# Second attention and differential layer: another order of norms, turnings and half output products

## The chip, the cores and the metric

One core of a Trainium2 chip runs the kernel; the other seven are idle. The metric is device time in microseconds of one execution, as the median of the runs.

## The reference

Two blocks of two layers each, on 256 tokens of width 1024, all in fp32. Each layer has a modulated norm, a mixer and a feed-forward part:

```
h = modulate(rmsnorm(x, g), shift, scale)      # layers 0 and 1: the first block
o = attention(q, k, v)                         # 0: stick-breaking, 1: forgetting (16 heads of 64)
x = x + gate * rmsnorm(o @ w_o, g_post)
...                                            # feed-forward with a short convolution, w_down
a  = rmsnorm(h) * (1 + sc1) + sh1              # layer 2: differential attention (8 heads of 2 x 64)
ac = rmsnorm(ctx) * (1 + csc1) + csh1          # 256 context tokens are keys and values too
p  = softmax(q k^T / 8) per map; w = p[0] - lam * p[1]
y  = (rmsnorm(w @ v) * subln * (1 - lam_init)) @ w_o
h  = h + g1 * y; h = h + g2 * swiglu(...)      # layer 3: short convolution as mixer
```

The forgetting attention of layer 1 adds the summed log forget gates to the scores ahead of a causal softmax. Layer 1 is the "second attention" of the title, layer 2 the differential layer.

## The kernel before, in words

Every fp32 product is made of three products of rounded parts: left high times weight high, left high times weight low, left low times weight high. ScalarE (ACT) rounds each half chunk of weights to its high part (`hi`, L1228), VectorE (DVE) subtracts it to get the low part (`lo`, L1735), TensorE uses both. Weights come in loads of 1 MB into four raw buffers; six split halves are held at once, and `hi` of a half waits until TensorE has ended the half six before it. The SP queue issues the loads in a fixed list, each when the buffer of the fourth load before it is free. Modulation vectors are made on VectorE, a row block at a time (`mod_step`, L1762), at places in its program that a plan fixes.

There is no planner at run time: each engine's program is written out in order, engines wait on semaphore counts, and so an instruction that waits holds everything behind it on its engine.

An output product (`token_parts`, L740 to L744) is cut into parts (k, t): k is one of eight weight halves (128 features), t one of two tiles of 128 tokens, with six matmuls of 512 columns, three for each column half c. A part (k, t, c) is a half product with three. The products of a tile and column half sum in one bank; when the last of a bank is done, the boundary's norms may start on it.

Second attention (layer 1). `tensor_causal` makes q and k of four groups j, two weight halves each, and between them calls `tensor_forgetting(step)`, as ScalarE and VectorE call their own functions of the same step. At step s: TensorE multiplies the values of heads s-4 and s-5 (L961, odd heads only), turns (transposes) the weights of head s-3 (L1054), and makes the scores of heads s and s+1 (L1069, even s). ScalarE copies out the values of s-4 (L1485, L1487), copies the turned weights of s-3 (L1536) and takes the exponential of s-1 (L1541, L1543). VectorE subtracts the output's low part (`vector_out`, L2050), norms head s-2 (L2100 to L2103), and takes masked scores and maximum of head s (L2113); then comes the plan's modulation product. Between steps 10 and 11 it has one `lo`. From step 13 TensorE also makes two parts of the output product in each step.

The boundary (`tensor_boundary`, `scalar_boundary`, `vector_boundary`) takes the output through gate and norms: squares (L1283) and roots on ScalarE, gated product (L1834), sum (L1843, L1846) and scaling (L1853) on VectorE, turnings on TensorE (L760), with 30 or 18 filling turnings (L772) between those of tile 0 and of tile 1.

Differential layer (layer 2). `tensor_differential` goes through 30 slots u; the first 20 have a projection unit each (`tensor_unit`, L1117 to L1119: four quarters of two features). The first unit is woven with the boundary: its quarters wait for tile 0's features, and `by_tile_second` turns tile 1. Slots 8 to 27 work on heads by position u-8: scores (L1178) of a position, turning (L1197) of the one before, values (L1188) of the one before that. `parts` says how many parts of the output product stand in a slot. `tensor_out(i)` (L1163) turns the outputs of two heads; ScalarE (L1634) and VectorE (L2208) then make their high and low parts, which (2i, 0) waits for.

The lines that the change touches are L827 to L835 (order of the output parts), L1075 (`parts`), L1127 (place of `by_tile_second`), L2000 to L2006 (`lo` between steps), and L2094 (place of `vector_out`).

Of the kernel before, what the change touches and what calls it, by code (L numbers as in the profile page):

```python
# [226 lines left out]
def build(nc, A, out):  # L227
# [3 lines left out]
    with stack:  # L231
# [561 lines left out]
        def tensor_program():  # L793
            pe.wait_ge(s_mem, 1)
            pe.wait_ge(s_cin[0], 16)
            for i in range(2):
                m = pe.matmul(bank(i), ones[0:1, :], first_row[:, 512 * i:512 * i + 512], start=True, stop=True)
            m.then_inc(s_crow0, 1)
            pe.wait_ge(s_const, 1)
            for t in range(2):  # L800
                if t == 0:
                    pe.wait_ge(s_row, ROW[0, "xn0"])
                else:
                    pe.wait_ge(s_xn1, 1)
                for k in range(KT):
                    m = pe.transpose(start_tile(k)[:, P * t:P * t + P], xn[:, t, P * k:P * k + P], ident[:, :])
                m.then_inc(s_tr, 1)
            for l in range(LAYERS):
                def o_ready(k, t):
                    if t == 0 and l < 2:  # L810
                        pe.wait_ge(s_ol, 8 * l + k + 1)
                    elif t == 0 and k % 2 == 0:
                        pe.wait_ge(s_ol, 16 + 4 * (l - 2) + k // 2 + 1)
                    if k == 0 and l == 0:

                        pe.wait_ge(s_w, 16 if t else 10)
                    if (k, t) == (0, 0) and l == 1:

                        pe.wait_ge(s_max, 24)
                        pe.wait_ge(s_w, H + 9)  # L820
                    if k == 0 and l == 2:

                        pe.wait_ge(s_ol, 16 + 2)
                    if k == 0 and l == 3:
                        pe.wait_ge(s_row, ROW[6, "b11"])

                order = token_order(KT, [1, 1, 1, 1] if l == 2 else [1, 1, 2])  # L827
                if l == 0:

                    order = [(k, 0) for k in range(6)] + [(k, 1) for k in range(4)] + \  # L830
                        [(k, 0, c) for c in range(2) for k in (6, 7)] + [(k, 1, c) for c in range(2) for k in range(4, 8)]
                elif l == 1:

                    order = [(k, t) for k in range(4) for t in range(2)] + [(4, 0), (5, 0)] + \
                        [(k, 0, c) for c in range(2) for k in (6, 7)] + [(k, 1, c) for c in range(2) for k in range(4, 8)]  # L835
                wo = token_parts(range(HALF["wo", l, 0], HALF["wo", l, 0] + KT), KT, order, oH, oL, o_ready)
                if l < 2:
                    tensor_causal(l, wo)
                elif l == 2:
                    tensor_differential(wo)  # L840
                else:
                    tensor_short_conv()
                for _ in wo:
                    pass
                tensor_boundary(2 * l + 1)
                for j in range(11):
                    if l in PARTED:
                        if j >= 2:
                            pe.wait_ge(s_usum, parted_count(l, j - 2) + 1)
                        if j == 0:  # L850
                            parted_boundary(HALF["gate", l, j, 0], parted_bank(j, 0), 2 * l + 1)
                        else:
                            parted_product(HALF["gate", l, j, 0], parted_bank(j, 0))
                        if j > 0:
                            pe.wait_ge(s_gsum, parted_count(l, j - 1) + 1)
                        parted_product(HALF["up", l, j, 0], parted_bank(j, 1))
                        continue
                    if j > 0:
                        pe.wait_ge(s_gconv, 2 * (11 * l + j))
                    if j == 0:  # L860
                        boundary_product(HALF["gate", l, j, 0], 4, 2 * l + 1)
                    else:
                        feature_product(HALF["gate", l, j, 0], 4)
                    if j > 0:
                        pe.wait_ge(s_mul, 11 * l + j)
                    feature_product(HALF["up", l, j, 0], 7)

                def a_ready(k, t):
                    if t == 0 and k % 2 == 0:
                        pe.wait_ge(s_al, 11 * l + k // 2 + 1)  # L870
                    if k == 0:
                        pe.wait_ge(s_row, ROW[2 * l + 1, "b11"])
                    if k == 0 and l in PARTED:
                        pe.wait_ge(s_gsum if t else s_usum, parted_count(l, 10 if t else 9) + 1)

                if l != 1:
                    gate_row(l, 5)
                token_product(range(HALF["down", l, 0], HALF["down", l, 0] + FT), FT, token_order(FT, [1] * 9 + [2], 1 if l < 2 else 2), aH, aL, a_ready)
                if l < 2:
                    by_tile_begin(2 * l + 2)  # L880
                elif l == 2:
                    tensor_boundary(6)
# [189 lines left out]
                            m.then_inc(s_sc, 1)  # L1072

        def tensor_differential(wo):
            parts = {20: 1, 21: 1, 22: 1, 23: 1, 24: 1, 25: 2, 26: 1, 27: 2, 28: 2}  # L1075
            for u in range(SLOTS):
                if u < len(UNIT_LIST):
                    tensor_unit(u)
                for _ in range(parts.get(u, 0)):
                    next(wo)  # L1080
                if u == 1:
                    gate_row(2, 2)
                if u == 2:
                    tensor_ctx()
                if 0 <= u - 2 < len(UNIT_LIST) and UNIT_LIST[u - 2] in QKU:
                    tensor_turn(*UNIT_LIST[u - 2])
                if u == 19:
                    tensor_out(0)
                    tensor_out(1)
                if u == 26:  # L1090
                    tensor_out(2)
                tensor_diff_position(u - 8)
                if u == 29:
                    tensor_out(3)

        def tensor_unit(u):

            g, t = UNIT_LIST[u]
            tt, o = t % 2, bank(unit_bank(u))
            sH, sL = (hH, hL) if t < 2 else (oH, oL)  # L1100
            if u == 0:
                pe.wait_ge(s_row, ROW[4, "b01"])
            if u >= 2:
                pe.wait_ge(s_dev, u - 1)
            for i in range(4):
                n = HALF["d", g, i // 2, i % 2]
                if t == 0:
                    pe.wait_ge(s_lo, n + 1)
                if g == 0:
                    pe.wait_ge(s_hl, HL[4, t, i])  # L1110
                if (g, t, i) in ((1, 2, 0), (1, 3, 0)):
                    pe.wait_ge(s_cl, 2 * tt + 2)
                wh, wl = (w.rearrange("p (k n) -> p k n", k=2) for w in split_weights(n))
                for j in range(2):
                    k = 2 * i + j
                    left, low = sH[:, k, P * tt:P * tt + P], sL[:, k, P * tt:P * tt + P]
                    pe.matmul(o, left, wh[:, j, :], start=(k == 0), stop=False)  # L1117
                    pe.matmul(o, left, wl[:, j, :], start=False, stop=False)  # L1118
                    m = pe.matmul(o, low, wh[:, j, :], start=False, stop=(k == KT - 1))  # L1119
                if t == UNITS[g] - 1:  # L1120
                    m.then_inc(s_half, 1)
                elif i == 3:
                    m.then_inc(s_tile, 1)
                if (u, i) == (0, 0):
                    transposes(4, 0, 2, 3)
                if (u, i) == (0, 3):
                    by_tile_second(4)  # L1127

        def tensor_ctx():
# [847 lines left out]
        def vector_causal(l):  # L1977
# [20 lines left out]
            at = 0  # L1998
            for j in range(1 - l, 4):
                for n in range(2):  # L2000
                    lo(1)
                    if j > 0:
                        step(at)
                    lo(1)
                    if j > 0:
                        step(at + 1)  # L2006
# [82 lines left out]
            lo(2)  # L2089

        def vector_forgetting(step):
            h = step - 4
            if 0 <= h < H:
                vector_out(1, h)  # L2094
            h = step - 2
            if 0 <= h < H:
                p = zs[h % 4]
# [7 lines left out]
            if h < H:  # L2105
# [6 lines left out]
                for i, cs in enumerate((slice(0, 128), slice(128, 384))):  # L2112
                    dve.tensor_tensor_reduce(out=p[:, cs], in0=z[:, cs], in1=y[:, cs], op0=ALU.add, op1=ALU.min, scale=-1.0,  # L2113
                                             scalar=-NEG, accum_out=forget_stat(h, i)).then_inc(s_max, 1)
            head_mods(1, step)

        def vector_differential():
# [360 lines left out]
```

## Time and profile before

| | |
|---|---|
| median of 3 runs | 1357.39 us (1357.38 to 1366.14) |
| profiled execution | 1360.33 us, its span 1359.1 us |
| mean granted TensorE clock | 0.997 |
| busy: TensorE, weight loads, VectorE, ScalarE | 96%, 84%, 79%, 57% of the span |
| DMA | 319.45 MB, mean 235 GB/s |

The profiled execution is one run with the hardware profiler on; its span runs from the first to the last instruction. Positions in us are from the span's start. Matmuls overlap in the trace, so a row's duration is longer than its distance to the next row. PEclk is the granted clock as a share of full speed.

### The profile page before, as it was taken

How to read it: one execution, taken by the hardware profiler on the slowest of the kernel's cores; microseconds unless marked ns; L12 is line 12 of the kernel's file. 1: busy time of each engine (PE TensorE's matmuls, PEld its weight loads, DVE VectorE, ACT ScalarE, POOL GpSimd, SP SyncE). 2: the span in 40 equal slices, each digit the busy share in tenths (PEclk: the TensorE clock that was granted, in tenths of full speed). 3: DMA queues.
4: the chain of work that ended last, by engine and by line, in shares of the span. 5: the costliest groups of instructions: out<-in, count | busy, mean ns of one | idle time of the engine just before them, and what ended most of it. 6: DMA issues, size and time to landing. Idle time of an engine off the chain costs nothing.

```text
span 1359.1 us, 20885 instructions
## 1 busy us (share of the span) xinstructions
PE 1308.8 (96%) x8142; PEld 1141.2 (84%) x8142; DVE 1079.4 (79%) x1691; ACT 768.9 (57%) x1330; POOL 45.3 (3%) x74
## 2 busy tenths in 40 slices
PE   6999999999999899999989999899999899999998
PEld 5898899998798699997777786688888799888887
DVE  6887888887868788789887886798887887877753
ACT  5755845453756575554574666775543644755541
POOL 0022000000024000000000000000000000000000
PEclk9999999999999899999999999999999999999999
DMA  9966577779577544667834433178788576357550
GB/s 381 358 259 230 178 303 283 266 290 370 194 292 277 182 156 166 255 256 274 339 125 155 171 121 128 63 265 312 290 295 337 219 268 263 136 189 295 222 206 34
DMA packets 46613, 319.45 MB, mean 235 GB/s; under 512 B 5217, under 2 KB 5809, under 8 KB 9522
## 3 DMA queue, kind: packets, MB, share of 16 engines
q1 hardware_dynamic: 46514, 318.11, 61.7%
q8 instruction: 65, 1.06, 0.3%
q14 instruction: 34, 0.28, 0.1%
HBM read 316.99 MB, written 1.10 MB: 234 GB/s over the span
## 4 chain that ended last, share of the span: by engine, by line
PE 65%; DVE 16%; DMA 8%; ACT 6%; issue 4%; SPq 0%; ACTq 0%; DVEq 0%
PE mat L667 10%; PE mat L702 6%; PE mat L704 6%; PE mat L703 6%; DVE wlo L1735 6%; PE mat L740 6%; PE mat L742 6%; PE mat L744 6%; PE mat L666 5%; DMA raw<-in_down 4%; ACT whi L1228 3%; DVE raw L1762 3%; PE mat L1117 2%; PE mat L1119 2%; PE mat L1118 2%
## 5 line engine op out<-in xcount | busy, mean ns | idle before, releaser
L1735 DVE TENSOR_TENSOR wlo<-raw,whi 128x1024 fp32r<-128x1024 f32 x393 | 476.5, 1224 | 147.2 <-ACT whi L1228 145.4
L1228 ACT ACTIVATE whi<-raw 128x1024 fp32r<-128x1024 f32 x393 | 406.0, 1052 | 202.6 <-DMA raw<-in_down 79.1
L702 PE MATMUL mat<-hHL,whi 128*128 128x256 f32 x1080 | 308.7, 286 | 3.1 <-DVE tmp L2285 2.9
L703 PE MATMUL mat<-hHL,whi 128*128 128x256 f32 x1080 | 306.0, 283 | 0.0
L704 PE MATMUL mat<-hHL,wlo 128*128 128x256 f32 x1080 | 305.9, 283 | 0.0
L1762 DVE SCALAR_TENSOR_TENSOR raw<-raw,cB 128x1024 f32<-128x1024 f32 x180 | 218.2, 1222 | 9.9 <-ACT cB L1366 5.9
L667 PE MATMUL mat<-hHL,whi 128*128 128x512 f32 x616 | 219.6, 396 | 0.0
L702 PEld LDWEIGHTS mat<-hHL,whi 128*128 128x128 f32 x1080 | 207.3, 192 | 7.9 <-DVE tmp L2285 4.5
L703 PEld LDWEIGHTS mat<-hHL,whi 128*128 128x128 f32 x1080 | 207.4, 192 | 0.1
L704 PEld LDWEIGHTS mat<-hHL,wlo 128*128 128x128 f32 x1080 | 207.4, 192 | 0.0
L666 PE MATMUL mat<-hHL,wlo 128*128 128x256 f32 x616 | 172.2, 280 | 0.3
L667 PEld LDWEIGHTS mat<-hHL,whi 128*128 128x128 f32 x616 | 115.7, 188 | 23.7
L666 PEld LDWEIGHTS mat<-hHL,wlo 128*128 128x128 f32 x616 | 116.3, 189 | 4.9 <-DVE hHL L1819 0.9
L740 PE MATMUL mat<-whi,aHL 128*128 128x512 f32 x352 | 113.8, 393 | 4.8 <-DVE wlo L1735 4.7
L742 PE MATMUL mat<-wlo,aHL 128*128 128x512 f32 x352 | 112.5, 390 | 0.0
L744 PE MATMUL mat<-whi,aHL 128*128 128x512 f32 x352 | 112.5, 390 | 0.0
L740 PEld LDWEIGHTS mat<-whi,aHL 128*128 128x128 f32 x352 | 65.6, 188 | 22.1 <-DVE wlo L1735 8.8
L744 PEld LDWEIGHTS mat<-whi,aHL 128*128 128x128 f32 x352 | 66.1, 188 | 13.9
L742 PEld LDWEIGHTS mat<-wlo,aHL 128*128 128x128 f32 x352 | 66.1, 188 | 13.5
L1723 ACT ACTIVATE aHL<-tmp 128x512 fp32r<-128x512 f32 x22 | 13.9, 632 | 66.8 <-DVE tmp L2304 66.8
L740 PE MATMUL mat<-whi,oHL 128*128 128x512 f32 x128 | 46.0, 411 | 3.9 <-DVE oHL L2208 2.1
L742 PE MATMUL mat<-wlo,oHL 128*128 128x512 f32 x128 | 43.9, 394 | 0.0
(241 smaller groups left out, 1890.7 us busy)
## 6 DMA issues: line engine op xcount, KB each, us to landing
raw<-in_mod SPq DMA_DIRECT2D x89, 1024.0 KB, 5.5
raw<-in_qkv SPq DMA_DIRECT2D x46, 1024.0 KB, 6.9
raw<-in_gate SPq DMA_DIRECT2D x44, 1024.0 KB, 5.4
raw<-in_up SPq DMA_DIRECT2D x44, 1024.0 KB, 5.0
raw<-in_down SPq DMA_DIRECT2D x44, 1024.0 KB, 6.0
raw<-in_wo SPq DMA_DIRECT2D x16, 1024.0 KB, 6.1
begin<-in_mod SPq DMA_DIRECT2D x6, 1024.0 KB, 15.4
gtb<-gates SPq DMA_DIRECT2D x8, 512.0 KB, 7.3
```

The lines of the kernel that those rows point to most:

```text
L666: pe.matmul(o[:, 0:256], wl, hH[:, k, :], start=False, stop=False)
L667: return pe.matmul(o, wh, both_parts(k), start=False, stop=(k == KT - 1))
L702: pe.matmul(o, wh[:, k, :], hH[:, k, :], start=(k == 0), stop=False)
L703: pe.matmul(o, wh[:, k, :], hL[:, k, :], start=False, stop=False)
L704: m = pe.matmul(o, wl[:, k, :], hH[:, k, :], start=False, stop=(k == KT - 1))
L740: pe.matmul(bank(2 * t + c), left, wh[:, 512 * c:512 * c + 512], start=(k == 0), stop=False)
L742: pe.matmul(bank(2 * t + c), left, wl[:, 512 * c:512 * c + 512], start=False, stop=False)
L744: m = pe.matmul(bank(2 * t + c), low, wh[:, 512 * c:512 * c + 512], start=False, stop=(k == nk - 1))
L1117: pe.matmul(o, left, wh[:, j, :], start=(k == 0), stop=False)
L1228: act.activation(whi[:, n % NSPL, :], raw[:, f % NRAW, 1024 * h:1024 * h + 1024], ACT.Copy).then_inc(s_hi, 1)
L1735: dve.tensor_tensor(out=wlo[:, n % NSPL, :], in0=raw[:, f % NRAW, 1024 * h:1024 * h + 1024], in1=whi[:, n % NSPL, :].bitcast(f32), op=ALU. ...
L1762: dve.scalar_tensor_tensor(out=src if last else prod[:, :], in0=src, scalar=1.0, in1=cB[:, c, :], op0=ALU.mult, op1=ALU.mult, accum_out=mo ...
```

## The change

Six edits, no work added or taken away. In the second attention, the last output parts stand in another order, VectorE's output subtraction goes behind norm and maximum of a step, and the `lo` between steps 10 and 11 goes behind step 11. In the differential layer, the output parts (4, 1) and (5, 1) are cut into halves and stand among the last parts, one part is moved from slot 25 on, with slots 26 and 27 taking the next ones and slot 28 one instead of two, and tile 1 is turned behind the third quarter of unit 0 instead of the fourth.

```diff
--- before.py
+++ after.py
@@ -824,7 +824,7 @@
                     if k == 0 and l == 3:
                         pe.wait_ge(s_row, ROW[6, "b11"])
 
-                order = token_order(KT, [1, 1, 1, 1] if l == 2 else [1, 1, 2])
+                order = token_order(KT, [1, 1, 2])
                 if l == 0:
 
                     order = [(k, 0) for k in range(6)] + [(k, 1) for k in range(4)] + \
@@ -832,7 +832,12 @@
                 elif l == 1:
 
                     order = [(k, t) for k in range(4) for t in range(2)] + [(4, 0), (5, 0)] + \
-                        [(k, 0, c) for c in range(2) for k in (6, 7)] + [(k, 1, c) for c in range(2) for k in range(4, 8)]
+                        [(6, 0, 0), (6, 0, 1), (4, 1, 0), (5, 1, 0), (7, 0, 0), (7, 0, 1), (6, 1, 0), (7, 1, 0)] + \
+                        [(k, 1, 1) for k in range(4, 8)]
+                elif l == 2:
+                    order = [(k, t) for k in range(4) for t in range(2)] + [(4, 0), (5, 0)] + \
+                        [(4, 1, 0), (5, 1, 0)] + [(k, 0, c) for c in range(2) for k in (6, 7)] + \
+                        [(6, 1, 0), (7, 1, 0)] + [(k, 1, 1) for k in range(4, 8)]
                 wo = token_parts(range(HALF["wo", l, 0], HALF["wo", l, 0] + KT), KT, order, oH, oL, o_ready)
                 if l < 2:
                     tensor_causal(l, wo)
@@ -1072,7 +1077,7 @@
                             m.then_inc(s_sc, 1)
 
         def tensor_differential(wo):
-            parts = {20: 1, 21: 1, 22: 1, 23: 1, 24: 1, 25: 2, 26: 1, 27: 2, 28: 2}
+            parts = {20: 1, 21: 1, 22: 1, 23: 1, 24: 1, 25: 1, 26: 1, 27: 2, 28: 1}
             for u in range(SLOTS):
                 if u < len(UNIT_LIST):
                     tensor_unit(u)
@@ -1123,7 +1128,7 @@
                     m.then_inc(s_tile, 1)
                 if (u, i) == (0, 0):
                     transposes(4, 0, 2, 3)
-                if (u, i) == (0, 3):
+                if (u, i) == (0, 2):
                     by_tile_second(4)
 
         def tensor_ctx():
@@ -2001,6 +2006,11 @@
                     lo(1)
                     if j > 0:
                         step(at)
+                    if (l, j, n) == (1, 3, 1):
+                        step(at + 1)
+                        lo(1)
+                        at += 2
+                        continue
                     lo(1)
                     if j > 0:
                         step(at + 1)
@@ -2089,9 +2099,6 @@
             lo(2)
 
         def vector_forgetting(step):
-            h = step - 4
-            if 0 <= h < H:
-                vector_out(1, h)
             h = step - 2
             if 0 <= h < H:
                 p = zs[h % 4]
@@ -2112,6 +2119,9 @@
                 for i, cs in enumerate((slice(0, 128), slice(128, 384))):
                     dve.tensor_tensor_reduce(out=p[:, cs], in0=z[:, cs], in1=y[:, cs], op0=ALU.add, op1=ALU.min, scale=-1.0,
                                              scalar=-NEG, accum_out=forget_stat(h, i)).then_inc(s_max, 1)
+            h = step - 4
+            if 0 <= h < H:
+                vector_out(1, h)
             head_mods(1, step)
 
         def vector_differential():
```

## Rows read from the trace of the kernel before

**Rows 1.** The page's first part: busy time, share of the span and instructions of each engine.

```profile
PE 1308.8 (96%) x8142; PEld 1141.2 (84%) x8142; DVE 1079.4 (79%) x1691; ACT 768.9 (57%) x1330; POOL 45.3 (3%) x74
```

**Rows 2.** Waits of SP's queue: us in total, times, longest.

```profile
SPq L580 <- DVE wlo L1735: 838.5, 174, 28.6
```

**Rows 3.** TensorE's timeline, second attention: start, us, engine, line, operation, operands, count, idle before.

```profile
440.35 0.55 PE L1054 MATMUL mat<-ident,att 128*128 128x128 f32 x3
443.50 0.90 PE L1054 MATMUL mat<-ident,att 128*128 128x128 f32 x3 [2.60 <-DVE att L2103]
...
451.97 0.93 PE L1069 MATMUL mat<-att 64*128 64x128 f32 x8
```

**Rows 4.** Stretch, length, busy of PE, PEld, DVE, ACT, POOL; granted clock; DMA share, GB/s.

```profile
442.50:443.00 0.50, 0.00 (x0) 0.00 (x0) 0.46 (x3) 0.50 (x4) 0.00 (x0) 0.77 0.00 0
...
449.50:450.00 0.50, 0.50 (x4) 0.42 (x3) 0.50 (x5) 0.19 (x2) 0.00 (x0) 0.91 0.01 0
...
468.00:478.00 10.00, 8.30 (x46) 6.80 (x46) 6.16 (x9) 7.52 (x21) 0.00 (x0) 1.00 0.59 211
```

**Rows 5.** VectorE's timeline of that place.

```profile
439.07 1.22 DVE L1762 SCALAR_TENSOR_TENSOR raw<-raw,cB 128x1024 f32<-128x1024 f32 x1
...
441.22 1.23 DVE L1735 TENSOR_TENSOR wlo<-raw,whi 128x1024 fp32r<-128x1024 f32 x1 [0.93 <-ACT whi L1228]
...
443.10 0.35 DVE L2103 TENSOR_SCALAR att<-att,st 128x256 f32<-128x256 f32 x1
```

**Rows 6.** ScalarE's timeline of that place.

```profile
441.82 0.47 ACT L1536 ACTIVATE att<-mat 128x384 f32<-128x384 f32 x1
...
442.57 0.49 ACT L1543 ACTIVATE att<-att,st 128x256 f32<-128x256 f32 x1
```

**Rows 7.** TensorE's timeline, end of the second attention's output product.

```profile
467.96 0.88 PE L961 MATMUL mat<-att 128*64 128x128 f32 x12
470.54 0.47 PE L740 MATMUL mat<-whi,oHL 128*128 128x512 f32 x1 [1.70 <-DVE oHL L2050]
...
477.91 0.39 PE L744 MATMUL mat<-whi,oHL 128*128 128x512 f32 x1
```

**Rows 8.** ScalarE's timeline, squares of the boundary behind it.

```profile
472.89 0.60 ACT L1283 ACTIVATE xn<-mat 128x512 f32<-128x512 f32 x1 [0.37 <-PE mat L744]
...
478.34 0.60 ACT L1283 ACTIVATE xn<-mat 128x512 f32<-128x512 f32 x1
```

**Rows 9.** The page's costliest groups: matmuls and weight loads of one line.

```profile
L740 PE MATMUL mat<-whi,aHL 128*128 128x512 f32 x352 | 113.8, 393 | 4.8 <-DVE wlo L1735 4.7
...
L740 PEld LDWEIGHTS mat<-whi,aHL 128*128 128x128 f32 x352 | 65.6, 188 | 22.1 <-DVE wlo L1735 8.8
```

**Rows 10.** TensorE's timeline, start of the differential layer.

```profile
687.67 1.03 PE L760 MATMUL mat<-ident,xn 128*128 128x128 f32 x8
690.08 0.51 PE L1117 MATMUL mat<-whi,hHL 128*128 128x512 f32 x1 [1.37 <-DVE hHL L1819]
```

**Rows 11.** VectorE's timeline of that place.

```profile
686.19 0.88 DVE L1853 TENSOR_SCALAR xn<-x,st 128x512 f32<-128x512 f32 x2 [1.15 <-ACT st L1295]
...
688.75 0.73 DVE L1808 TENSOR_SCALAR tmp<-mat,modc 128x128 f32<-128x128 f32 x2 [0.39 <-PE mat L760]
```

**Rows 12.** TensorE's timeline, end of the differential layer.

```profile
857.57 0.63 PE L1163 MATMUL mat<-ident,cB 128*128 128x128 f32 x4
...
863.33 1.05 PE L1188 MATMUL mat<-att,tmp 128*128 128x128 f32 x8
...
866.96 0.60 PE L1163 MATMUL mat<-ident,cB 128*128 128x128 f32 x4
869.06 0.47 PE L740 MATMUL mat<-whi,oHL 128*128 128x512 f32 x1 [1.50 <-DVE oHL L2208]
```

**Rows 13.** VectorE's timeline of that place.

```profile
855.26 1.28 DVE L2216 TENSOR_REDUCE st<-mat 128x1 f32<-128x512 f32 x2
...
875.74 0.69 DVE L1834 TENSOR_TENSOR xn<-mat,gtb 128x512 f32<-128x512 f32 x1
```

## The prediction

> **What bounds the kernel now.** I read the page first. TensorE is busy for 96% of the span [rows 1], so a gain can come only from the few places where it stands still or runs slowly; the list of waits of TensorE's queue says where those are, and the timelines of TensorE, VectorE (DVE) and ScalarE (ACT) around each say why. The DMA queue's own waits come next: it waits 838.5 us for VectorE to free a buffer [rows 2], so loads follow the consumption, and what is won early should be carried through.
>
> The largest stall inside a layer is in the second attention. TensorE ends the turning (transposes) of head 8 at 440.9, stands 2.60 us, and turns head 9 at 443.50 [rows 3]. The granted clock falls from the higher of its two levels (2.4 GHz) to the lower (1.2) within the stretch 442.5 to 443.0 (mean 0.77, so at about 442.77) and is back in the stretch 449.5 to 450.0 (0.91, so at about 449.55) [rows 4]. Between 443.50 and 449.55 TensorE therefore worked 6.05 us at half speed: 3.0 us lost, beside the 2.60 us. The stretch 468 to 478, which holds another stand, kept 1.00 [rows 4].
>
> **Second attention: the split moved behind step 11, output behind the norms.** Before: VectorE ends the modulation product of step 10 at 440.3, waits for ScalarE's high part, makes the low part of output weight half 5 (1.23 us from 441.22), subtracts the output of heads 6/7, and only then norms head 9, whose last part starts at 443.10 and ends at 443.45 [rows 5]. The norm (reciprocal and two scalings, some 0.75 us together) needs nothing that is late, so it would start at 440.3 and end at 441.05: head 9 is turned at 441.1 and the 2.60 us shrink to 0.2. What is late next is twofold. The values of head 9 need ScalarE's copy of the turned head, which stands behind the exponential of head 10 (442.57 plus 0.49) and takes 0.47 [rows 6]: 443.5. TensorE, with 0.55 us of turning and 0.93 us of scores [rows 3], is there at 442.5 and waits 1.0. The turning of head 10 needs its norm, and the split is now queued ahead of that: norm 9 until 441.05, maximum 0.65, the subtraction (its ScalarE copy is ready at 441.9) until 442.3, product 1.22, split 1.15, norm 0.75, so 445.4. TensorE, after 0.88 us of values [rows 7], is there at 444.4 and waits 1.0 again. Then 0.3 us of turning and twelve output matmuls of 0.23 us bring head 11's turning to 448.6 and the next scores to 449.0, which stood at 451.97 [rows 3]: **2.95 us less**. The split delays the load behind it on SP's queue (issued after its buffer is free) by some 2.3 us; its user, output half 6, is first split five steps later. The eight outputs moved behind norms cost nothing elsewhere: their readers are output products several steps later. Bounds: nothing gained, if the clock falls again (3.0 back), and 5.6 if neither new wait came. I take 2.95, since each duration in it is that of a neighbouring row and neither new wait comes near the one that let the clock fall.
>
> **Second attention: order of the last half products.** Before, after the values of heads 14/15 (467.96 plus 0.88) TensorE stands 1.70 us for the output of the last heads [rows 7]. Eleven half products follow; 33 matmuls start between 470.54 and 477.91, so a matmul takes 0.23 and a half product 0.69. In the new order three half products (2.07) stand in the stall and the product ends at 476.4 instead of 478.15. But its two columns of tile 0, which start the norms, finish at 471.6 and 472.4 instead of 471.4 and 472.8: ScalarE's second square, at 472.89, comes 0.2 earlier, and the fourth, which waited for the very end at 478.34 [rows 8], comes 0.36 earlier, being then bound by ScalarE's own order of squares and roots. The chain behind it sets the boundary. So of 1.7 us **0.36 are kept**; the rest becomes a new wait of about 1.3 us ahead of the first turnings. Bounds 0 and 1.7; the near row is ScalarE's.
>
> **Splitting whole output products in two.** The matmuls are the same in number, and each of the 352 of the listed form already has its own weight load of 188 ns, which overlaps [rows 9]. I cost it at nothing. The Trainium skill, TensorE: Matmul & The Clock Gate, in "Step-by-step: what each phase is for", says that a weight load is decoupled so that one load serves many matmuls; by that rule halves of the differential layer's two newly split products would need up to six loads more, 1.1 us at this row's 188 ns. The trace disagrees here, since whole products have one load for each matmul too.
>
> **Differential layer, start.** Before, the fourth quarter of unit 0 runs, then tile 1 is turned at 687.67, and unit 1 starts at 690.08 after a wait of 1.37 [rows 10]. The scaled rows start at 686.19 and take 0.88 [rows 11], so behind the third quarter (over at 686.3) the turnings can run from 686.7 to 687.6, a microsecond earlier, and the fourth quarter covers the wait. VectorE then is held by a split until 688.3, starts its pair at 688.3 instead of 688.75 [rows 11], and unit 1 starts at about 689.6: **0.48 us less**, bounds 0 and 1.0.
>
> **Differential layer, end.** One product is moved from slot 25 on and one half of two products behind the last turning. The scores of the last head start 1.45 us earlier, but VectorE's split stays ahead of their maximum, which remains at 855.26 [rows 13]; so the turning of output 2 stays at 857.57, now with a stand of about 1.6 us ahead of it instead of an output product. Then (3,1) fills a short wait ahead of (4,0), (4,1) is gone, and the last values start at 862.5 instead of 863.33 [rows 12]. The last output's norm follows 0.8 earlier, and its turning, at 866.96 behind (5,1), goes to 865.4. ScalarE's and VectorE's splits of the next weights then stand ahead of the copies, so (6,0,0) comes at 867.9 instead of 869.06, with two half products inside the wait. Ten instead of eight half products remain: the product ends at 874.8, against 874.6. The norms' chain on VectorE starts 1.15 earlier and is held once, by the whole product (the gated product at 875.74 [rows 13] goes to 875.0): **0.75 us less**. Bounds: 0.4 lost (two half products more, with no earlier start), 1.5 gained.
>
> **Sum.** 2.95 + 0.36 + 0.48 + 0.75 = 4.5 us. The profiled execution took 1360.33 us (span 1359.1), which gives 1355.8; the median is 2.94 lower, so **1352.9 us**.
>
> **Rivals.**
> 1. *The clock falls again in the second attention.* For: three short stands within 4.5 us, with small matmuls between them, where it fell before. Against: it fell 1.85 us into one unbroken stand, and no new one there exceeds about 1.0. The 3.0 us stay lost: 1355.9. Chance 0.13.
> 2. *The gain is absorbed.* A feed-forward stage bound by loads would eat it: 1357. For: TensorE waits for weights in the down products. Against: the queue waits for buffers far longer [rows 2]. Chance 0.12.
> 3. *Slower: the clock falls at the new stands.* The place is the 1.6 us ahead of output 2, the 1.3 us at the boundary, and the second attention. At 3.0 us in the differential layer, 2.2 at the boundary (thirty filling turnings at half speed, less what waits anyway) and 3.0 in the attention, the change loses about 3.6: 1361. It decides if a stand shorter than 1.3 us suffices; the 1.70 us stand at 1.00 [rows 4, 7] speaks against. Chance 0.08.
> 4. *More is won*, because the new waits in the attention or the boundary are smaller than I make them: 1350. Chance 0.07. That the edits don't reach the machine in this order is left out: each queue runs as written.
>
> **How the numbers follow.** The forecast has 0.60, with its own range 1351 to 1355. To hold eight in ten with the first two rivals, the range is 1350 to 1357.8. A measurement of this kernel tells about 1% (13.6 us) from no change; only an effect beyond all the bounds above crosses it: faster 0.02, same 0.95, slower 0.03.
>
> **What would show it.** Right: the stand of 2.60 us at head 9 gone, two of about 1 us after it, the granted clock 1.00 through 440 to 452; no stand between the last values and (7,0,0), one of 1.3 us ahead of the boundary's turnings; unit 1 of the differential layer 2.9 us behind the first turning of tile 1, where it was 2.4; a stand of 1.6 us ahead of output 2. Wrong: a clock of 0.50 in either place, a boundary that starts as late as before, or the down products longer by what was won.

## The result: 0.2 to 0.3% less, without the largest step of the forecast

The changed kernel took 1356.2 us (median of 20 runs, 1354.0 to 1363.1), the kernel before 1359.5 in 20 runs, the three shown ahead of the prediction among them. The ratio is 0.9977 [0.9967, 0.9988], that is 3.1 us less (1.6 to 4.5). Its profiled execution took 1358.5 us. The two profiles differ by only 1.8 us of span, and TensorE's matmuls, which are the same in number and order of stages, show where. A stand is time in which TensorE waits; a row has it in brackets, with what ended it. Lines of the changed kernel, called after, stand five to ten further down than the same lines of the kernel before: L1059 is L1054, L1541 is L1536. The page of after, first its head:

```profile
span 1357.3 us, 20885 instructions
## 1 busy us (share of the span) xinstructions
PE 1307.3 (96%) x8142; PEld 1138.7 (84%) x8142; DVE 1079.7 (80%) x1691; ACT 768.4 (57%) x1330; POOL 44.6 (3%) x74
```

TensorE bounds the kernel as before [rows 1]. The next fence is TensorE's timeline of after in the second attention, where before it had one stand of 2.60 us [rows 3]:

```profile
441.75 0.55 PE L1059 MATMUL mat<-ident,att 128*128 128x128 f32 x3
442.84 0.55 PE L1059 MATMUL mat<-ident,att 128*128 128x128 f32 x3 [0.55 <-DVE att L2110]
443.32 0.93 PE L1074 MATMUL mat<-att 64*128 64x128 f32 x8
444.99 0.88 PE L966 MATMUL mat<-att 128*64 128x128 f32 x12 [0.74 <-ACT att L1541]
447.05 0.55 PE L1059 MATMUL mat<-ident,att 128*128 128x128 f32 x3 [1.19 <-DVE att L2110]
447.35 1.07 PE L740 MATMUL mat<-whi,oHL 128*128 128x512 f32 x2
...
452.19 0.93 PE L1074 MATMUL mat<-att 64*128 64x128 f32 x8
```

Three stands, 0.55 + 0.74 + 1.19 = 2.48 us, have come in place of the 2.60 us. Behind the last of them the granted clock falls: a pair of output matmuls takes 1.05 to 1.07, where at the higher level it takes 0.62. The windows of after (length, busy of PE, PEld, DVE, ACT, POOL, granted clock, DMA share, GB/s) date it and show that two other new stands kept the clock:

```profile
442.00:455.00 13.00, 10.52 (x61) 7.64 (x60) 11.94 (x40) 7.30 (x25) 3.61 (x6) 0.87 0.60 231
447.00:448.00 1.00, 0.95 (x5) 0.86 (x6) 1.00 (x5) 0.37 (x1) 0.25 (x1) 0.75 0.57 90
450.00:451.00 1.00, 1.00 (x4) 0.81 (x3) 1.00 (x4) 0.00 (x0) 0.00 (x0) 0.54 1.11 467
470.00:480.00 10.00, 8.85 (x49) 7.30 (x48) 7.08 (x12) 7.62 (x24) 0.00 (x0) 1.00 0.65 235
856.00:866.00 10.00, 8.40 (x51) 7.00 (x50) 6.80 (x11) 7.69 (x21) 0.00 (x0) 1.00 0.11 31
```

A mean of 0.87 over 13 us is 3.4 us at the lower level (0.13 / 0.5 x 13), from about 447.5 to 450.9, which loses up to 1.7 us (an estimate: half of them). Before it was 6.8 us long [rows 4]. At the other places of the change TensorE's timeline of after reads:

```profile
476.39 0.39 PE L744 MATMUL mat<-whi,oHL 128*128 128x512 f32 x1
477.93 1.09 PE L760 MATMUL mat<-ident,xn 128*128 128x128 f32 x8 [1.15 <-DVE xn L1858]
...
689.48 1.06 PE L760 MATMUL mat<-ident,xn 128*128 128x128 f32 x8 [0.35 <-DVE xn L1858]
...
692.04 0.50 PE L1122 MATMUL mat<-whi,hHL 128*128 128x512 f32 x1
...
859.42 0.63 PE L1168 MATMUL mat<-ident,cB 128*128 128x128 f32 x4 [1.48 <-ACT xn L1653]
...
864.31 1.05 PE L1193 MATMUL mat<-att,tmp 128*128 128x128 f32 x8
...
867.20 0.66 PE L1168 MATMUL mat<-ident,cB 128*128 128x128 f32 x4 [0.47 <-DVE cB L2232]
...
869.72 0.47 PE L740 MATMUL mat<-whi,oHL 128*128 128x512 f32 x1 [0.47 <-DVE oHL L2218]
```

The boundary's turnings wait 1.15 us behind a product that ends at 476.8, unit 1 of the differential layer has no wait (1.37 before [rows 10]), output 2 is turned behind a stand of 1.48, and the 1.50 us ahead of half product (6,0,0) [rows 12] are 0.47.

Since each product's matmuls keep their place in the stages, the start of the n-th matmul of two traces can be subtracted. What a stage is longer (+) or shorter (-), worked out so for the first pair of profiles and for a second pair, in which both kernels ran again on one chip (experiments 1 and 2):

```
stage (its first and last matmul)                after - before   again: after - before
start-up, layer 0, feed-forward (0 - 2933)            +1.4              +0.7
second attention, heads 8 to 13 (2933 - 3081)         -1.2              +1.2
its end and the boundary (3081 - 3160)                -0.4              -0.4
feed-forward of layer 1 (3160 - 4490)                 +2.8              +0.2
differential layer, start (4490 - 4600)               -0.7              -0.7
its middle (4600 - 5300)                              -0.1              -0.1
its end and the boundary (5300 - 5460)                -0.7              -0.7
feed-forward behind it (5460 - 6400)                  -3.0              -1.1
all the rest (6400 - 8141)                             0.0               0.0
```

Three places give the same in both pairs: 0.4 + 0.7 + 0.7 = 1.8 us. The second attention changes its sign, and the feed-forward stages, which the change doesn't touch, move by up to 3 us either way. Within those it is the down products: the piece of the last such stage that makes the 3.0 us (matmuls 6370 to 6400) took 9.9 us before, 7.9 before again, 6.9 after, 6.8 after again.

### The profile page after: what moved, and what is told of

The parts are those of the page before. It is cut to its first block, busy times and chain, and to the rows that moved or that the text cites. A ratio compares the mean times of both kernels' runs of the same rounds, so it can differ in the third digit from the quotient of the medians.

```text
span 1357.3 us, 20885 instructions
## 1 busy us (share of the span) xinstructions
PE 1307.3 (96%) x8142; PEld 1138.7 (84%) x8142; DVE 1079.7 (80%) x1691; ACT 768.4 (57%) x1330; POOL 44.6 (3%) x74
## 4 chain that ended last, share of the span: by engine, by line
PE 64%; DVE 18%; DMA 7%; ACT 7%; issue 4%; SPq 0%; POOL 0%; ACTq 0%; DVEq 0%; POOLq 0%
PE mat L667 11%; DVE wlo L1740 7%; PE mat L702 6%; PE mat L740 6%; PE mat L704 6%; PE mat L703 6%; PE mat L742 6%; PE mat L744 6%; PE mat L666 5%; ACT whi L1233 3%; DMA raw<-in_down 3%; DVE raw L1767 3%; PE mat L1122 2%; PE mat L1124 2%; PE mat L1123 2%
```

## Experiments

**The theories.** Theory: the clock's fall in the second attention varies from execution to execution, so that the 3.0 us of one profile are not the change's to win, and the rest of the edit only trades stands; the steady gain is what the last half products and the two ends of the differential layer give. Rivals: the edit on VectorE does win its 2.95 us, and something else gives it back; or the difference between the kernels is a drift of the down products.

**1 and 2. Both kernels again, on one chip, five rounds.**

> The kernel before once more, as a control: ratio 1.000. In its profile the second attention, from the start of head 8's turning to the scores of heads 14/15, should take about 11.6 us again if the clock falls at the stand of 2.6 us in every execution, and about 8.6 to 9 if the fall was a chance of that execution. The down product of layer 1 (from its first matmul to the turnings behind it), which took 3 us longer in the changed kernel's profile, and that of layer 2, which took 3 us less: theory 'loads' (the times of these two stages swing by a few us between executions of one kernel) expects them 1 us or more off the first profile of before; theory 'absorbed' (the earlier start makes the first of them wait for loads) expects them within 0.5 us of it.

> The changed kernel once more: ratio to before 0.9965 to 0.9985. Theory 'clock': the new waits of about 0.6, 0.7 and 1.2 us still let the clock fall in some executions, so the second attention stretch takes 10.4 us with a fall and about 8.7 without. Theory 'loads' expects layer 1's down product to swing against the first profile of this kernel by 1 us or more; theory 'absorbed' expects it again some 2.5 us longer than in before.

Measured: the kernel before 1358.45 us, 0.9995 [0.9979, 1.0011] against its own further runs on that chip (1358.6 in 33 runs); after 1356.29 us, 0.998 [0.9964, 0.9996]: 2.7 us less (0.5 to 4.9). The kernel before, again, in TensorE's timeline:

```profile
441.08 0.55 PE L1054 MATMUL mat<-ident,att 128*128 128x128 f32 x3
444.23 0.55 PE L1054 MATMUL mat<-ident,att 128*128 128x128 f32 x3 [2.60 <-DVE att L2103]
...
446.78 0.55 PE L1054 MATMUL mat<-ident,att 128*128 128x128 f32 x3 [0.34 <-DVE att L2103]
...
450.35 0.93 PE L1069 MATMUL mat<-att 64*128 64x128 f32 x8
```

and in a window of it:

```profile
442.00:455.00 13.00, 10.43 (x74) 7.68 (x74) 11.42 (x39) 6.76 (x24) 3.08 (x4) 1.00 0.64 232
```

The same kernel, the same stand of 2.60 us, and this time the clock stays at 1.00. From head 8's turning to the scores there are 9.27 us, where the first profile had 11.62 (440.35 to 451.97, [rows 3]) and after has 10.44 (441.75 to 452.19). Head 10's turning, which waited for nothing at the lower clock, waits 0.34 here. So the fall cost 2.35 us of this stretch, and without it the edit trades 2.60 + 0.34 = 2.94 us of stands for 2.48 and wins 0.46.

**3. The two VectorE edits of the second attention alone.** Of the diff, these parts on the kernel before:

```diff
+                    if (l, j, n) == (1, 3, 1):
+                        step(at + 1)
+                        lo(1)
+                        at += 2
+                        continue
...
         def vector_forgetting(step):
-            h = step - 4
...
+            h = step - 4
+            if 0 <= h < H:
+                vector_out(1, h)
             head_mods(1, step)
```

> Only VectorE's two edits in the second attention (split behind step 11, output subtraction behind the norms). Forecast by the sum: 2.95 us less, ratio 0.9978, second attention stretch 8.7 us instead of 11.6. By theory 'clock' (falls again as in the changed kernel's profile): 1.2 us less, ratio 0.9991, stretch 10.4.

Measured: 1358.0 us, 1.0003 [0.9983, 1.0023], that is between 2.3 us won and 3.1 lost. TensorE's timeline:

```profile
443.42 0.55 PE L1054 MATMUL mat<-ident,att 128*128 128x128 f32 x3 [0.55 <-DVE att L2105]
...
445.57 0.88 PE L961 MATMUL mat<-att 128*64 128x128 f32 x12 [0.74 <-ACT att L1536]
447.63 0.76 PE L1054 MATMUL mat<-ident,att 128*128 128x128 f32 x3 [1.19 <-DVE att L2105]
...
471.35 0.47 PE L740 MATMUL mat<-whi,oHL 128*128 128x512 f32 x1 [1.70 <-DVE oHL L2055]
```

and two windows:

```profile
442.00:455.00 13.00, 10.52 (x66) 7.64 (x63) 11.94 (x40) 7.88 (x26) 4.19 (x6) 0.87 0.60 229
...
470.00:476.00 6.00, 4.65 (x14) 3.70 (x15) 3.12 (x4) 3.15 (x9) 0.00 (x0) 0.72 0.68 255
```

The three stands are those of after to the hundredth, and so are the 3.4 us at the lower clock behind them. The forecast's largest term, 2.95 us of 4.5, is worth nothing that 12 runs can see, and 2.95 lies outside the interval. Besides, the old stand of 1.70 us, which kept 1.00 in the first profile of before [rows 4, 7], is here followed by 3.4 us at the lower level.

**4. The split two steps later still.** On after, so that the split stands behind step 13 instead of 11, and with it behind the norm of head 10 too:

```diff
                     if (l, j, n) == (1, 3, 1):
                         step(at + 1)
-                        lo(1)
...
-                if at >= 16:
+                if at == 13 or at >= 16:
                     lo(1)
```

> The changed kernel with the moved split two steps further back, behind step 13. Theory 'split': the split ahead of head 10's norm is what makes the last of the three waits (1.19 us) and, with it, the fall of the clock: that wait goes to 0.2 or less, the granted clock stays 1.00 through the stretch, which takes 8.4 us, and the kernel is 1 to 2 us faster than the changed one (ratio to before 0.996 to 0.997). Rival 'ScalarE': the wait for the copy of the turned head (0.74 us) remains and the clock falls all the same; the gain over the changed kernel is under 1 us.

Measured: 1354.67 us, 0.9965 [0.9949, 0.998]: 4.8 us less than before (2.7 to 6.9) and 1.6 less than after on the same chip. What makes the last stand of after is on VectorE's timeline of after: the split (1.41 us) ahead of the norm of head 10, as the forecast had it.

```profile
444.93 1.41 DVE L1740 TENSOR_TENSOR wlo<-raw,whi 128x1024 fp32r<-128x1024 f32 x1
446.26 0.15 DVE L2107 RECIPROCAL st<-st 128x2 f32<-128x2 f32 x1
```

With the split moved on, TensorE's timeline has two stands and the window no fall:

```profile
446.28 0.55 PE L1059 MATMUL mat<-ident,att 128*128 128x128 f32 x3 [0.55 <-DVE att L2109]
...
448.42 0.88 PE L966 MATMUL mat<-att 128*64 128x128 f32 x12 [0.74 <-ACT att L1541]
449.23 0.55 PE L1059 MATMUL mat<-ident,att 128*128 128x128 f32 x3
```

```profile
442.00:455.00 13.00, 11.71 (x91) 9.16 (x90) 12.82 (x42) 8.76 (x30) 4.61 (x6) 1.00 0.29 113
```

The stretch from head 8's turning to the scores is 7.61 us (445.18 to 452.79), against 10.44 in after and 8.4 expected: 1.19 for the stand, 1.6 for the clock. The profiled execution, at 1360.58 the slowest of the ten, had the lower level elsewhere, as in the windows 344 to 350 and 668 to 674 (0.72 each).

**5 and 6. Each VectorE edit by itself, one execution each.** First `lo(1)` behind step 11 without the change of `vector_forgetting`, then that change without the split's:

> Only the split moved behind step 11; the output subtraction stays ahead of the norms. Theory 'chain of two' (the subtraction then waits for ScalarE's copy of the values of heads 6/7 and holds the norm of head 9 as the split did): the wait ahead of head 9's turning is still 1.8 to 2.2 us, against 2.60 in before and 0.55 with both edits. Rival 'split alone' (it is the split that holds the norm): that wait is 0.9 us or less.

> Only the output subtraction moved behind norm and maximum; the split stays between steps 10 and 11. Theory 'chain of two': the wait ahead of head 9's turning is 2.1 to 2.4 us, shorter by the 0.34 us of the subtraction alone. Rival: under 1.5 us, if the subtraction's wait for ScalarE was what held the norm.

Measured: 1363.45 and 1359.82 us, beside 1358.81 for the kernel before; one execution each tells nothing of a microsecond, but the stands do. TensorE's timeline with the split alone:

```profile
450.72 0.55 PE L1054 MATMUL mat<-ident,att 128*128 128x128 f32 x3 [2.19 <-DVE att L2108]
```

and with the output subtraction alone:

```profile
445.57 0.55 PE L1054 MATMUL mat<-ident,att 128*128 128x128 f32 x3 [2.27 <-DVE att L2100]
...
448.37 0.55 PE L1054 MATMUL mat<-ident,att 128*128 128x128 f32 x3 [0.59 <-DVE att L2100]
```

Alone they take 0.41 and 0.33 off the 2.60 us, together 2.05. Whichever of the two is left ahead of the norm waits for ScalarE, and holds the norm with it. VectorE's timeline has the subtraction in the first, and the split in the second:

```profile
449.58 0.43 DVE L2055 TENSOR_TENSOR oHL<-tmp,oHL 128x256 fp32r<-128x256 f32 x1 [1.66 <-ACT oHL L1487]
449.92 0.16 DVE L2105 RECIPROCAL st<-st 128x2 f32<-128x2 f32 x1
```

```profile
443.63 1.23 DVE L1735 TENSOR_TENSOR wlo<-raw,whi 128x1024 fp32r<-128x1024 f32 x1 [0.68 <-ACT whi L1228]
444.77 0.16 DVE L2097 RECIPROCAL st<-st 128x2 f32<-128x2 f32 x1
```

**7, 8 and 9. The other three parts alone, one execution each.** The order of the last half products of layer 1; the parts for layer 2 (its order, `25: 1` and `28: 1`); and `(u, i) == (0, 2)` for `(0, 3)`, each as in the diff of the change.

> Only the order of the last half products in the second attention. From the values of heads 14/15 to the first product of the feed-forward: 0.36 to 0.45 us less than in before (18.15 us from 467.96 to 486.11), the stand of 1.70 us gone and one of 1.1 to 1.3 us ahead of the boundary's first turnings. Rival 'whole stand': 1.7 us less and no new stand.

> Only the order at the end of the differential layer (output parts in halves, one part a slot back). From the position of slot 24's scores to the first product of the feed-forward: 0.65 to 0.75 us less than in before, with a new stand of about 1.5 us ahead of the turning of output 2 and about 0.5 ahead of output 3's. Rival 'two halves too many': no gain or a loss up to 0.4 us, if the earlier start of tile 0's columns does not carry through.

> Only the turning of tile 1 behind the third quarter of the differential layer's unit 0. From that layer's first turnings to unit 1's second quarter: 0.70 us less, as in the changed kernel's two profiles (the sum had 0.48), with the fourth quarter standing inside the wait. Rival: nothing, if the gain there came from another edit upstream.

Measured: 1359.25 and 1356.49 us beside 1358.81; 1357.87 beside 1360.25 (the median of 17 runs). The three stages concerned, which repeat within 0.1 us where no fall of the clock lies in them, say more than these totals: against the second profile of before the boundary is 0.38 shorter in the first, the differential layer's end 0.67 in the second, its start 0.65 in the third. One row of TensorE's timeline of each, in that order:

```profile
479.72 1.09 PE L760 MATMUL mat<-ident,xn 128*128 128x128 f32 x8 [1.16 <-DVE xn L1854]
```

```profile
857.16 0.63 PE L1167 MATMUL mat<-ident,cB 128*128 128x128 f32 x4 [1.49 <-ACT xn L1652]
```

```profile
686.87 1.06 PE L760 MATMUL mat<-ident,xn 128*128 128x128 f32 x8 [0.38 <-DVE xn L1853]
```

So the three gains don't need each other, and each new stand belongs to its own part.

**10. The stand of 1.48 us ahead of output 2 taken away.** The forecast put it down to the split that VectorE makes ahead of the last maxima. On after:

```diff
                 vector_diff_maxima(u - 9)
+                if u == 26:
+                    lo(1)
...
-                if 25 <= u < 30 and u != 28:
+                if 26 <= u < 30 and u != 28:
                     lo(1)
```

> The changed kernel with VectorE's split of slot 25 put behind the two maxima of slot 26. Theory 'split first' (the split stands ahead of the last head's maximum and so makes the stand of 1.5 us ahead of the turning of output 2): that stand goes, the stretch from slot 25's scores to the feed-forward is 1.0 to 1.5 us shorter than in the changed kernel, ratio to before 0.9965 to 0.9975. Rival 'copies': ScalarE's and VectorE's splits ahead of output 3's copies take it back, and it is under 0.4 us shorter.

Measured: 1355.54 us, 0.9966 [0.995, 0.9982]. The differential layer's end is 2.66 us shorter than in the second profile of before, against 0.67 for after: 2.0 more, where 1.0 to 1.5 were expected. Ahead of the turning of output 2 lie 1.65 us of them, the rest behind it. Its profile lost the clock elsewhere, in the second attention and again in the down product of layer 1, as a window of it shows:

```profile
667.00:677.00 10.00, 8.21 (x24) 6.32 (x24) 5.42 (x6) 5.36 (x10) 0.00 (x0) 0.66 0.96 349
```

That is 6.8 us at the lower level. What the 2.0 us are worth in the time is told better by the next pair, which keeps the clock in the second attention.

**11 and 12. Both further moves together, and the split of experiment 4 again, on one chip.**

> The changed kernel with both: the split behind step 13 in the second attention and slot 25's split behind the maxima in the differential layer. Sum of the single effects against the changed kernel: 1.1 us (no wait ahead of head 10's turning), about 1 us (fewer falls of the clock there) and 1.0 to 1.5: ratio to before 0.9950 to 0.9965. In its profile no fall of the clock between head 8's turning and the output product's end.

> The kernel with the split behind step 13 once more. Its ten timed executions had one with a mean granted clock of 0.997 or less, where 14 of 32 of the changed kernel and 25 of 45 of before had one: theory 'split' expects at most 3 of 10 to 12 again, and a ratio to before of 0.995 to 0.998; if the first count was chance, half of them.

Measured: 1351.26 us for both moves, 0.9936 [0.9916, 0.9955], the best of all, 8.7 us less than before (6.1 to 11.4); 1353.08 us for the split of experiment 4 alone, 0.9946 [0.9927, 0.9965]. The difference of 1.8 us, of six runs each, is not clear of noise by itself; it agrees with the profiles, in which the end of the differential layer is 1.9 us shorter with both moves. There output 2 is turned as soon as its product ends, in TensorE's timeline:

```profile
855.00 0.62 PE L744 MATMUL mat<-whi,oHL 128*128 128x512 f32 x2
855.46 0.60 PE L1168 MATMUL mat<-ident,cB 128*128 128x128 f32 x4
...
862.94 0.66 PE L1168 MATMUL mat<-ident,cB 128*128 128x128 f32 x4 [0.48 <-DVE cB L2233]
```

The mean granted clock of the timed runs tells less than it seems. At or below 0.997 were 17 of 33 and 6 of 12 runs of before on the first chip (23 of 45, where the expectation above has 25) and 10 of 17 on the last; 9 of 20 and 5 of 12 of after; 6 of 12 and 7 of 12 in experiments 3 and 10; 1 of 10 and none of 6 with the split behind step 13, and none of 6 with both moves. But this mean takes in the whole run, and the one run of experiment 4 among them is its profiled one, which kept the clock in the second attention. One stretch of 3.4 us at the lower level gives 0.999 (1.7 of 1357, an estimate), so 0.997 needs two, and the start of the run can be one of them, by its record alone. TensorE's timeline of before and its window there, then the window of after:

```profile
18.69 1.05 PE L742 MATMUL mat<-wlo,hHL 128*128 128x512 f32 x2
```

```profile
16.00:22.00 6.00, 4.30 (x10) 3.46 (x11) 5.41 (x8) 3.76 (x7) 0.00 (x0) 1.00 1.02 422
```

```profile
16.00:22.00 6.00, 4.27 (x13) 3.43 (x14) 5.43 (x8) 3.75 (x7) 0.00 (x0) 0.72 1.03 425
```

The pair takes 1.05 us in before, as at the lower level, where the record has 1.00. So the counts agree with fewer falls behind the further move, but don't say where they were; that the move keeps the clock in the second attention rests on three profiles of three, against none of four in after's order. And 5 of 20 and 2 of 12 runs of after have a mean of 1.000, which leaves room for at most 1.4 us at the lower level: by this record, after's clock doesn't fall there in every execution either.

## Why the prediction was wrong

**The second attention, 2.95 us: the step that failed.** Its working of the queues held: stands of 0.2, 1.0 and 1.0 us were forecast, 0.55, 0.74 and 1.19 came, released by the engines named (the split, put at 1.15 us, took 1.41). What failed is the term of the clock: 3.0 us lost before, none after. Of the 2.95 us, 2.35 were the clock's, by the two profiles of before, and some 0.5 us is all that the stands give. Two things were wrong. The fall was taken from one execution as if every execution had it, and "no new one there exceeds about 1.0" as a reason that it would go. Twelve profiles sort by the order on VectorE (low time from the mean of the window 442 to 455 or from [rows 4]; stretch from head 8's turning to the scores, in the same order):

```
order on VectorE                 stands               us at the lower clock    stretch, us
before (5 profiles)              2.60 (+ 0.34)        6.8, 3.4, 3.4, 0, 0      11.62, 10.35, 10.41, 9.27, 9.26
after's (4 profiles)             0.55 + 0.74 + 1.19   3.4, 3.4, 3.4, 3.4       10.44, 10.45, 10.46, 10.46
split behind step 13 (3)         0.55 + 0.74          0, 0, 0                  7.61, 7.61, 7.64
```

On the mean of these profiles the stretch is 10.18 us before and 10.45 after: the clock takes back the 0.46 us of the stands and 0.3 more. Four profiles don't say how often the clock falls in after's timed runs, some of which kept it, so the step is worth between -0.3 and +0.5 us. Rival 1, held at 0.13, is what happened in these profiles, but its price of 3.0 us was not: after's fall costs 1.6. That its 1355.9 us lay nearest to the 1356.2 measured is luck, as it was counted from the low base below; from the true one it would be 1358.0.

**The time to start from: 2.1 us too low.** The sum was taken from the median of three runs, 1357.39; with 17 more it is 1359.47. The two errors add: of the 3.3 us between the 1352.9 forecast and the 1356.2 measured, 2.1 are the base and 1.2 the gain, 4.5 forecast and 3.3 measured from the true base (3.1 by the ratio). The 1356.2 lies in the stated range, which the first two rivals had widened; the forecast's own ended at 1355.

**What a measurement tells: mis-sized.** 1% was called about what can be told from no change. With 20 runs a side the interval is 0.1% either way, so a change of 0.2% is told from none. Each profile for itself is blind to it, as the down products alone swing by 3 us.

**The other steps.** The boundary: 0.36 forecast, 0.40 measured, with a wait of 1.15 for 1.3. The differential layer's start was too small: 0.48 forecast, 0.70 measured. Unit 1 comes 2.56 us behind the turning of tile 1 instead of 2.9, since it waits for nothing. Its end: 0.75 forecast, 0.7 measured; the stand of 1.6 ahead of output 2 is 1.48. Shifted back by the 1.86 us that after lagged before there, the last values start at 862.45 (862.5 forecast) and (6,0,0) at 867.86 (867.9). The cause given for that stand was shown by experiment 10. The split of whole products costs nothing, as forecast: 8142 matmuls have 8142 weight loads in both traces. The Trainium skill, TensorE: Matmul & The Clock Gate, in "Step-by-step: what each phase is for", says that with loads apart from matmuls one load can serve many; in both traces here each matmul has its own, so halves had none to lose.

**The other rivals.** The gain was not absorbed by the feed-forward (rival 2): its stages moved by +2.8 and -3.0 in one pair and +0.2 and -1.1 in the other, not by what was won. The clock kept 1.00 at the new stands of 1.15 and 1.48 us in the windows of after, so rival 3's price came due in the second attention alone.

**Summed by the rows:** 0.40 + 0.70 + 0.70 = 1.8 us for the three steady steps, and -0.3 to +0.5 for the second attention: 1.5 to 2.3 us, beside 1.6 to 4.5 and 0.5 to 4.9 measured. Two things stay open: where the rest of the 3.1 us comes from, if it is more than noise, and why the down products swing so. The one behind the differential layer, 6.9 and 6.8 us in after and 9.9 and 7.9 before, is not shown to be after's gain: it took 7.0, 7.2 and 6.8 in experiments 7, 8 and 5, each with one part of the change, and 8.6 and 8.5 with the split behind step 13.

## What to carry to other kernels

Ask of a drop of the granted clock whether other executions of the same kernel have it, ahead of pricing it: here it made 2.35 us of a term of 2.95, and two of five profiles of the same order don't have it. Where one stall is split into several short ones, sum them against the old ones (2.48 us against 2.94 here) and look for the last one's cause at once: here a further move of that cause took 2.8 us off the stretch in the profile, and 1.6 us off the time of after on the same chip. Stages subtracted matmul by matmul show gains of half a microsecond that whole times, with down products swinging by 3 us, hide.

## What was not expected of the hardware

The clock at one and the same stand of 2.60 us fell for 6.8 us, for 3.4 us or not at all in five profiles of an unchanged order; the stand of 1.70 us kept it in the first profile and lost it in experiment 3. Three stands of 0.55, 0.74 and 1.19 us, none as long as either, lost it in four profiles of four, though some timed runs of after kept it, while single ones of 1.15 and 1.48 us kept it in after. And an untouched down product took 6.8 to 9.9 us in executions of kernels that issue the same loads for it.
